# A token gather with the picks stationary, its rows copied and turned, in a mixture-of-experts layer

### Which function is being tuned?

```python
logits = jnp.dot(xf, w_router) + b_router
top_v, top_e = lax.top_k(logits, TOP_K)          # 4 of 32
gates = jax.nn.softmax(top_v, axis=-1)
...
xb = x_ext[tok]                                  # the tokens of one expert
gu = jnp.dot(xb, w_gate_up[e]) + b_gate_up[e]    # 1024 -> 2048
gate = jnp.minimum(gu[:, :D_FF], SWIGLU_LIMIT)
up = jnp.clip(gu[:, D_FF:], -SWIGLU_LIMIT, SWIGLU_LIMIT)
act = gate * jax.nn.sigmoid(SWIGLU_ALPHA * gate) * (up + 1.0)
y = jnp.dot(act, w_down[e]) + b_down[e]          # 1024 -> 1024
```

### Which lines change?

The gather makes `pick` stationary and moves x1 in two runs of 512 columns, which write the two halves of the partitions of bank 7. ScalarE copies that bank to SBUF, four transposes turn it back into bank 7, and VectorE's product with the gain reads that in another order. The gather stands behind both halves of the spread. The bias of the first expert is added ahead of the first gather, and the filler products in the router's tail are wide ones.

```diff
-WARM = (12, 2, 4, 2)
+WARM = (12, 2, 1, 1)
...
+            def gathered_rows(n, dst):            # ScalarE
+                act.wait_ge(gathered, n + 1)
+                act.activation(dst, bank[7][:, :], ACT.Copy).then_inc(xr_ready, 1)
+            gathered_rows(0, up_c)
...
                 sigmoid(n)
+                gathered_rows(n + 1, y_sb)
                 turned(n, act_t, bank[6])
...
-                return dve.tensor_tensor(xe_t, bank[7][:, :].rearrange("p (k n) -> p k n", k=KD),
-                                         g2_run[:, :].unsqueeze(2).broadcast_to([P, KD, CAP]), ALU.mult)
+                return dve.tensor_tensor(xe_t.rearrange("p (c b) n -> p c b n", c=2),
+                                         bank[7][:, :].rearrange("p (b c n) -> p c b n", b=4, c=2),
+                                         g2_run[:, :].rearrange("p (c b) -> p c b", c=2).unsqueeze(3).broadcast_to([P, 2, 4, CAP]),
+                                         ALU.mult)
...
-            keep_warm(WARM[2])
+            def keep_dense(n):
+                for _ in range(n):
+                    pe.matmul(bank[1][:, :], ones[:, :], xres[:, 0, 0:BANK], start=True, stop=True)
...
             def gather(n):
                 pe.wait_ge(picked, n + 1)
-                for k in range(KD):
-                    for t in range(T):
-                        q, j = k // RUN, k % RUN
-                        rows = xres[:, t, q * RUN * P:(q + 1) * RUN * P].rearrange("p (m j) -> p j m", j=RUN)[:, j, :]
-                        mm = pe.matmul(bank[7][:, k * CAP:(k + 1) * CAP], rows, pick[:, t, :],
-                                       start=(t == 0), stop=(t == T - 1))
+                for t in range(T):
+                    for c in range(2):
+                        mm = pe.matmul(bank[7][c * CAP:(c + 1) * CAP, :], pick[:, t, :], xres[:, t, c * BANK:(c + 1) * BANK],
+                                       start=(t == 0), stop=(t == T - 1), skip_group_check=True)
                 mm.then_inc(gathered, 1)
+            def turn_rows(n, src):
+                pe.wait_ge(xr_ready, n + 1)
+                runs = src.rearrange("p (q m j) -> p q j m", q=2, j=RUN)
+                for b in range(2 * RUN):
+                    mm = pe.transpose(bank[7][:, b * P:(b + 1) * P], runs[:, b // RUN, b % RUN, :], ident[:, :])
+                mm.then_inc(xr_turned, 1)
...
                 turn_slots(now, bank[6])
-                gather(now + 1)
-                if meanwhile:
-                    meanwhile(0)
-                    meanwhile(1)
-                else:
-                    spread(now - 1, tint(n - 1 if n else NE - 1), 0)
+                for t in range(T):
+                    if meanwhile:
+                        meanwhile(t)
+                    else:
+                        spread(now - 1, tint(n - 1 if n else NE - 1), t)
+                gather(now + 1)
                 turn_act(now, bank[6])
-                if not meanwhile:
-                    spread(now - 1, tint(n - 1 if n else NE - 1), 1)
+                turn_rows(now + 1, y_sb)
                 down(now, lap, n, round_no, act_t)
...
+            tinted(0, 0, 0, 0)
             gather(0)
+            turn_rows(0, up_c)
```

More of the change, by code:

```diff
@@ L350, in layer_kernel @@
         gathered = sem("gathered")
+        xr_ready = sem("xr_ready")
+        xr_turned = sem("xr_turned")
         xe_ready = sem("xe_ready")
@@ L745, in experts @@
                 sigmoid(base + n)
+                gathered_rows(base + n + 1, y_sb)
                 turned(base + n, act_t, bank[6])
@@ L756, in _ @@
                 with act.Fori(1, ROUNDS) as r:
+                    gathered_rows(r * NE, up_c)
                     experts(r * NE)
@@ L954, in _ @@
             turned_1(1)
+            dve.engine_nop().then_inc(gu_read, 1)
             for t in range(T):
@@ L990, in _ @@
             dve.tensor_reduce(pmax[:, :], pos[:, :, :], AX.XY, ALU.max).then_inc(pmax_ready, 1)
-            dve.engine_nop().then_inc(gu_read, 1)
             def gained():
-                return dve.tensor_tensor(xe_t, bank[7][:, :].rearrange("p (k n) -> p k n", k=KD),
-                                         g2_run[:, :].unsqueeze(2).broadcast_to([P, KD, CAP]), ALU.mult)
+                return dve.tensor_tensor(xe_t.rearrange("p (c b) n -> p c b n", c=2),
+                                         bank[7][:, :].rearrange("p (b c n) -> p c b n", b=4, c=2),
+                                         g2_run[:, :].rearrange("p (c b) -> p c b", c=2).unsqueeze(3).broadcast_to([P, 2, 4, CAP]),
+                                         ALU.mult)
             def expert(e, n, last=False):
@@ L1016, in expert @@
                 if not last:
-                    dve.wait_ge(gathered, n + 2)
+                    dve.wait_ge(xr_turned, n + 2)
                     gained().then_inc(xe_ready, 1)
             def experts(base, flagged=None):
-                dve.wait_ge(gathered, base + 1)
+                dve.wait_ge(xr_turned, base + 1)
                 dve.wait_ge(ld_g2, 16)
@@ L1318, in _ @@
             route(1, 1)
-            keep_warm(WARM[2])
+            def keep_dense(n):
+                for _ in range(n):
+                    pe.matmul(bank[1][:, :], ones[:, :], xres[:, 0, 0:BANK], start=True, stop=True)
             rank = bank[ACC[2]]
+            keep_dense(WARM[2])
             pe.wait_ge(mask_ready, 1)
@@ L1324, in _, with tinted @@
             pe.matmul(rank[:, NE:2 * NE], ones[:, :], mask[:, 0, :], start=True, stop=False)
-            keep_warm(WARM[3])
+            keep_dense(WARM[3])
             pe.wait_ge(mask_ready, 2)
             pe.matmul(rank[:, NE:2 * NE], before, mask[:, 1, :], start=False, stop=True).then_inc(ranks, 1)
+            def tinted(base, lap, n, round_no):
+                u = tint(n)
+                u_lap = TINT.count(u)
+                pe.wait_ge(gu_read, base + LAP * lap + n + 1)
+                pe.wait_ge(ld_brow[u], 16 * (TINT_LOADS[u] * round_no + u_lap * lap + tints_before(n)) + 16)
+                for i in range(4):
+                    h, c = i // 2, i % 2
+                    mm = pe.matmul(bank[h][c * CAP:(c + 1) * CAP, :], ones[32 * i:32 * i + 1, 0:CAP],
+                                   brow[32 * i:32 * i + 1, u, :], start=True, stop=False, skip_group_check=True)
+                mm.then_inc(brow_used, 1)
             def gather(n):
                 pe.wait_ge(picked, n + 1)
-                for k in range(KD):
-                    for t in range(T):
-                        q, j = k // RUN, k % RUN
-                        rows = xres[:, t, q * RUN * P:(q + 1) * RUN * P].rearrange("p (m j) -> p j m", j=RUN)[:, j, :]
-                        mm = pe.matmul(bank[7][:, k * CAP:(k + 1) * CAP], rows, pick[:, t, :],
-                                       start=(t == 0), stop=(t == T - 1))
-                mm.then_inc(gathered, 1)
+                for t in range(T):
+                    for c in range(2):
+                        mm = pe.matmul(bank[7][c * CAP:(c + 1) * CAP, :], pick[:, t, :], xres[:, t, c * BANK:(c + 1) * BANK],
+                                       start=(t == 0), stop=(t == T - 1), skip_group_check=True)
+                mm.then_inc(gathered, 1)
+            def turn_rows(n, src):
[4 more added lines that the diff above has]
+                mm.then_inc(xr_turned, 1)
             def start_sum(t):
@@ L1365, in spread @@
                     mm.then_inc(y_spread, 1)
[L1367 to L1377, removed]
             def gate_up(base, lap, n, round_no):
                 now = base + LAP * lap + n
-                tinted(base, lap, n, round_no)
+                if n:
+                    tinted(base, lap, n, round_no)
                 pe.wait_ge(xe_ready, now + 1)
@@ L1453, in last_two @@
                 turn_slots(now, bank[6])
+                for t in range(T):
+                    spread(now - 1, tint(n - 1), t)
                 gather(now + 1)
-                spread(now - 1, tint(n - 1), 0)
                 turn_act(now, bank[6])
-                spread(now - 1, tint(n - 1), 1)
+                turn_rows(now + 1, y_sb)
                 gate_up(base, 0, n + 1, round_no)
@@ L1468, in experts @@
             def experts(base, round_no, meanwhile=None):
-                if not meanwhile:
-                    pe.wait_ge(bank6_read, base + 1)
                 expert(base, 0, 0, round_no, meanwhile)
@@ L1490, in _ @@
                 with pe.Fori(1, ROUNDS) as r:
+                    pe.wait_ge(bank6_read, r * NE + 1)
+                    tinted(r * NE, 0, 0, r)
                     gather(r * NE)
+                    turn_rows(r * NE, up_c)
                     experts(r * NE, r)
```

### Where does the old version spend its time?

How to read it: one execution, slowest core, us unless ns; L and a number is a source line. 1 busy time by engine, 2 the same in 40 slices (tenths; PEclk the granted TensorE clock), 3 DMA queues, 4 the chain that set the end, 5 groups by cost and what they waited for, 6 DMA issues and landing times.

```text
span 1106.5 us, 13234 instructions
## 1 busy us (share of the span) xinstructions
PE 1095.8 (99%) x5427; PEld 487.2 (44%) x5427; DVE 191.7 (17%) x466; ACT 121.5 (11%) x260; POOL 5.2 (0%) x22
## 2 busy tenths in 40 slices
PE   9999999999999999999999999999999999999998
PEld 5755555344444444444444444433344444444442
DVE  2153331011111111111111111111111111111111
ACT  2034420000000000000000000000000000000000
POOL 1000000000000000000000000000000000000000
PEclk9999997899999999999999999999999999999999
DMA  9942695799999999999999999999999999999971
GB/s 348 348 184 77 264 386 229 307 423 429 428 429 428 427 429 428 428 428 427 429 428 429 428 427 428 429 429 427 429 427 429 429 427 428 428 427 429 426 328 40
DMA packets 40348, 424.52 MB, mean 384 GB/s; under 512 B 6336, under 2 KB 7400, under 8 KB 15496
## 3 DMA queue, kind: packets, MB, share of 16 engines
q1 hardware_dynamic: 40312, 424.23, 91.5%
q10 hardware_dynamic: 16, 0.00, 0.0%
HBM read 423.18 MB, written 1.05 MB: 383 GB/s over the span
## 4 chain that ended last, share of the span: by engine, by line
PE 99%; DVE 0%; ACT 0%; issue 0%; POOL 0%; DVEq 0%; POOLq 0%
PE bank L1392 40%; PE bank L1425 20%; PE bank L1336 11%; PE bank L1360 6%; PE bank L1081 5%; PE bank L1375 3%; PE bank L1267 3%; PE bank L1410 2%; PE bank L1103 1%; PE bank L1115 1%; PE bank L1401 1%; PE bank L1153 1%; PE bank L1061 1%; PE bank L1349 1%; PE bank L1249 0%; PE bank L1160 0%
## 5 line engine op out<-in xcount | busy, mean ns | idle before, releaser
L1392 PE MATMUL bank<-ring,xe_t 128*64 128x512 f32 x2048 | 448.8, 596 | 0.0
L1392 PEld LDWEIGHTS bank<-ring,xe_t 128*64 128x64 f32 x2048 | 144.8, 137 | 302.6 <-issue 302.6
L1425 PE MATMUL bank<-ring,late 128*64 128x512 f32 x992 | 221.9, 600 | 0.7 <-ACT late L720 0.7
L1008 DVE TENSOR_SCALAR gate_c<-bank 128x512 f32<-128x512 f32 x32 | 22.2, 693 | 732.0 <-PE bank L1392 732.0
L1425 PEld LDWEIGHTS bank<-ring,late 128*64 128x64 f32 x992 | 68.8, 138 | 148.2 <-issue 125.1
L1336 PE MATMUL bank<-pick,xres 128*128 128x64 f32 x1024 | 127.1, 284 | 0.9 <-DVE pick L977 0.9
L1336 PEld LDWEIGHTS bank<-pick,xres 128*128 128x128 f32 x1024 | 126.0, 200 | 1.0 <-DVE pick L977 1.0
L1360 PE MATMUL bank<-late,s_sb 64*128 64x512 f32 x256 | 71.7, 639 | 0.7 <-ACT late L726 0.7
L710 ACT ACTIVATE s_sb<-bank 128x256 f32<-128x256 f32 x32 | 12.3, 383 | 458.1 <-PE bank L1401 458.1
L1081 PE MATMUL bank<-ring 128*128 128x512 f32 x128 | 58.9, 600 | 0.2 <-issue 0.2
L726 ACT ACTIVATE late<-bank 128x512 f32<-128x512 f32 x32 | 19.1, 597 | 237.7 <-PE bank L1425 237.7
(11 more groups left out here) (189 smaller groups left out, 386.3 us busy)
## 6 DMA issues: line engine op xcount, KB each, us to landing
ring<-in_w_gate_up SPq DMA_DIRECT2D x128, 2048.0 KB, 20.9
ring<-in_w_down SPq DMA_DIRECT2D x63, 2048.0 KB, 17.6
ring<-in_w_in SPq DMA_DIRECT2D x5, 2048.0 KB, 16.0
ring<-in_w_out SPq DMA_DIRECT2D x2, 2048.0 KB, 10.4
ring<-in_w_in SPq DMA_DIRECT2D x2, 1024.0 KB, 8.8
ring<-in_w_down SPq DMA_DIRECT2D x2, 1024.0 KB, 28.6
ring<-in_attn_bias SPq DMA_DIRECT2D x1, 1536.0 KB, 19.1
xres<-in_x SPq DMA_DIRECT2D x2, 512.0 KB, 3.8
```

The source lines that it names most:

```text
L1008: dve.tensor_scalar(gate_c, bank[0][:, :], LIMIT, None, ALU.min).then_inc(gate_cut, 1)
L1392: mm = pe.matmul(bank[h][c * CAP:(c + 1) * CAP, :], xe_t[:, k, :], w[:, k % RUN, at:at + BANK], start=False, stop=(k == KD - 1), skip_grou ...
L1425: mm = pe.matmul(dst[c * CAP:(c + 1) * CAP, :], turned[:, at:at + CAP], w[:, k % DRUN, c * BANK:(c + 1) * BANK], start=(k == 0), stop=(k = ...
```

### How fast was the old version?

| | |
|---|---|
| time, median of 3 runs | 1110.2 us (1108.31 to 1110.48) |
| the profiled execution: its time, its span | 1108.35 us, 1106.5 us |
| busy: TensorE, VectorE, ScalarE | 1095.8, 191.7, 121.5 us |
| chain that ended last | TensorE 99% |
| gather, L1336, 1024 products of 64 columns | 127.1 us |
| gate and up, L1392 | 448.8 us |
| down, L1425 | 221.9 us (992 of them) |
| spread, L1360 | 71.7 us |
| first bias, L1375 | 35.7 us |
| turning the activation, L1410, 128 transposes | 24.3 us |
| ScalarE's copy of one bank of 512 columns | 0.597 us each |
| DMA, in the experts | 428 GB/s |

### What was predicted before the run?

TensorE, on 99% of the chain of waits, was taken as the bound until the weight loads end it. Of 34 us saved about 24 are kept; with 3 and 3 us from the router's tail, 30 us: 1080 us, 1070 to 1094.

### Faster or slower?

Run time went down by 2.8%.

The changed kernel takes 1078.66 us (median of 4 runs, 1074.96 to 1080.84) against 1109.26 us, a ratio of 0.972 with a 95% interval of 0.969 to 0.975: 30.6 us less. The profiled execution took 1080.84 us, with a span of 1079.0 us (1106.5 before).

The account below looks back on a forecast made before the run.

Parts of the forecast that it names:

- The gather's price: Gather in each expert: four products of 512 columns, partition halves overlapping, take 1.75 us where the old gather cost 3.81 us.
- The way to a slower kernel: Gather: its two halves don't overlap, 3.4 us of products, over 1 us more per expert, near 1140 us; slower 0.07.
- The transposes: Four transposes of the copied rows, before down: about 0.7 us, mostly filling a gap the second spread filled before.
- the prediction's 5.8 us from the slots to down: Each expert, slots to down: 5.8 us instead of 6.9, so 1.1 us an expert, 34 us over 31.
- What the loads leave of it: Expert weight loads: they end the kernel once the stock is used, so about 24 us of 34 is kept.
- a landed stock of some 22 us: End of kernel: weights' last bytes land near 1073 us, last down starts at 1095.79, allowing about 22 us.
- a little DMA time won back: First experts: some idle DMA time is won back, bringing the 22 us the stock allows to about 24 us.
- The router's tail: Stretch before the first expert: about 3 us from bias and shorter gather, 3 us more from the clock.
- 3 us for the bias and the shorter gather: Router's tail: the bias moved ahead and the shorter gather start the first expert about 3 us earlier.
- 3 us for the clock: Router's tail: if denser work partly holds up the 1.2 GHz clock, 3 us come back and DMA starts earlier.
- 24 and 6 us: Whole kernel: about 24 us kept from the experts' rounds, 3 and 3 us from the router's tail, together 30 us.

### Why the prediction came out at the right time, with some steps off

The main cause of the 30.6 us: the new gather, with the order around it, makes each expert's round on TensorE 1.29 us shorter (28.80 to 27.51 us), until the expert weights, 29.4 us for each at 428 GB/s, set the end. With the gather part alone the kernel took 1081.41 us, 27.2 us less than the 1108.59 us of the kernel before beside it. Some 3 us of that go with TensorE's clock: at 0.991, the one mean granted clock that executions of both met, it is 24.4 us (1081.92 against 1106.28 to 1106.36 us).

**The gather's price.** The prediction put the new gather at 1.75 us on the ground that the two partition halves overlap, as gate and up's do. It measured 1.86 us for four products, 0.47 us each, where the old gather took 3.81 us for 16 products. (A product is two instructions here, so the 1024 of L1336 are 512 products.) The old one was held by its weight loads, as far as the profile's page shows: they fill 126.0 of its 127.1 us. The new one has a quarter of them, and they take 16.0 us:

```profile
L1336 PE MATMUL bank<-pick,xres 128*128 128x64 f32 x1024 | 127.1, 284 | 0.9 <-DVE pick L977 0.9
L1336 PEld LDWEIGHTS bank<-pick,xres 128*128 128x128 f32 x1024 | 126.0, 200 | 1.0 <-DVE pick L977 1.0
...
L1363 PE MATMUL bank<-xres,pick 128*64 128x512 f32 x256 | 65.3, 633 | 0.0
...
L1363 PEld LDWEIGHTS bank<-xres,pick 128*64 128x64 f32 x256 | 16.0, 140 | 44.7 <-issue 43.1
```

The way to a slower kernel, halves that don't overlap and 1140 us, didn't occur. Its price was too high besides: 3.4 us in place of 1.75 turns the 5.8 us that the prediction had from the slots to down into 7.45, 0.55 us more than before, which is some 17 us in all and not 30. The Trainium skill's page "TensorEngine Tiling (Array Packing)", section "Key Properties", says that different tiles of the array can execute products in parallel; the trace agrees, with 0.47 us for a product with half the array's columns against 0.92 us for a float32 product of the same width over all of them (two instructions of 0.46 us, 58.9 us over 128 of them in the profile before).

**The transposes.** The four transposes that turn the copied rows back were put at 0.7 us and mostly hidden; they measured 0.67 us. The term built on them was mis-sized: the prediction's 5.8 us from the slots to down comes out only if the 1.74 us from the activation's turn to down stay as they were, as a floor that the copy of the turned activation sets. In the kernel before, the copy of the activation had ended at 606.17 us (605.57 + 0.60), and down started only at 606.52, as the second half of the spread stood ahead of it in TensorE's order. The distance is 1.44 us now, the activation's turn and the transposes one after the other, and down starts 0.05 us after the copy's end (608.41 us, against 607.76 + 0.60). So the transposes do lie in time that the copy takes anyway, and a round saved 1.29 us and not 1.1, 40 us over 31 experts and not 34.

**What the loads leave of it.** The prediction kept about 24 us, from a landed stock of some 22 us and a little DMA time won back. The mechanism held: rounds stay at 27.5 us until about 770 us and then stretch to 29.5 us. Doing the transposes twice, 15 us more of TensorE's time, cost nothing (1076.79 us). Leaving out a quarter of gate and up's columns in the loads gave 1060.55 us, about what the changed kernel's span comes to with its stretched rounds put back to 27.5 us (1079.0 less some 18 us, an estimate from its rounds).

The two sizes were off. From the end of the loads to the end of the span it is 14.3 us instead of 33.7, so 19.4 us of stock were used and not 22, as the last down starts 3.6 us after the loads' end (1068.28 us, 1064.7). And the loads ended 8.1 us earlier, 6.6 us with the gather part alone, where about 2 us had been put on the gather. The larger part of that is the time from 202 to 208 us, in which the loads stood still before. There the clock matters: in the traces of the two kernels with the old gather it was at 1.2 GHz for about 10 us within the first expert, in those of the four kernels with the new one for about 3 us or not at all. Over whole executions its mean was 0.986 to 0.991 in twelve of the kernel before and 0.991 to 0.997 in four with the gather part alone. What keeps it up is not shown.

The Trainium skill's page "DMA: Bandwidth & Descriptors", section "Where 436 GB/s comes from", puts the ceiling of the port fabric at 435 GB/s. The 428 GB/s that the traces of both kernels hold for over 800 us lie just under it and move with neither kernel. The same section names about 358 GB/s as what binds transfers between HBM and SBUF; these loads come from HBM and ran above that, and the measurement decides.

**The router's tail.** The prediction gave it 3 us for the bias and the shorter gather, and 3 us for the clock. This step failed on top of the gather. By itself, with the old gather, the tail gained 6.5 us (1102.13 us); beside the new gather it moved 1081.41 to 1078.66 us, 2.7 us, with intervals that overlap (0.971 to 0.9766 and 0.969 to 0.9751). Most of it goes with the clock. At the same mean granted clock of an execution, the gather part alone and the whole change take the same time: 1080.9 and 1080.84 us at 0.993, 1077.53 against 1078.1 and 1079.22 us at 0.997. With the old gather, at 0.989, the tail is worth some 1 us: 1106.98 and 1107.26 us, against 1107.68 to 1108.68 without it. In the profiled execution the first gate and up started at 172.81 us for 173.54 before, 0.7 us earlier and not 3. The timeline of the changed kernel shows why:

```profile
162.86 2.05 PE L1335 MATMUL bank<-xres,ones 128*128 128x512 f32 x2
...
164.71 0.47 PE L1344 MATMUL bank<-sig_g,s_sb 128*128 128x32 f32 x2
...
165.11 1.99 PE L1354 MATMUL bank<-brow,ones 1*64 1x512 f32 x8
...
167.02 3.56 PE L1363 MATMUL bank<-xres,pick 128*64 128x512 f32 x8
```

At the lower clock the wide filler (L1335) takes twice as long and the last rank product (L1344) stands behind it: 164.71 us, against 162.86 us before, where the clock was still up. The fair comparison is the gather part alone, with the old fillers and the old place of the bias, whose clock had fallen by then as well:

```profile
164.12 0.47 PE L1345 MATMUL bank<-sig_g,s_sb 128*128 128x32 f32 x2
...
165.48 3.68 PE L1364 MATMUL bank<-xres,pick 128*64 128x512 f32 x8 [0.89 <-DVE pick L988]
```

So at the lower clock the wide filler holds the rank product back by 0.6 us, and with the bias in its way too the first gather starts at 167.02 us and not at 165.48. Where the clock held (the transposes done twice, up to there the same code but for these), the filler took 1.10 us and the first gate and up started at 168.96 us. So the total came out right by luck in part. Its terms, 24 and 6 us, were nearer to 27 and 3 with the parts put back alone; at equal clock, by these few executions, the gather is worth the 24, the bias next to nothing, and the clock the rest, some twice the 3 us that it was given. Kernels with the tail did run at a higher mean clock: with the old gather 0.989 to 0.997 in nine executions, against 0.986 to 0.991 in the twelve without it; with the new one 0.993 to 1.000 in four, against 0.991 to 0.997 in four. Whether the wide fillers or the earlier bias have a share in that stays open: the same tail ran at 0.55 in one execution and at 1.00 in another (164 to 171 us).

### What carries over to other kernels?

Where an engine is busy all the time and the loads are almost as long, reckon both: the engine's saving is kept only until the landed stock is used up, so the last load's landing, the time from there to the end and the loads' idle time at the start bound what a faster engine can bring. To prove such a bound, add work to the engine (it should be free) and take bytes from the loads (that should pay). A product with small moving operands behind full weight loads can be cheaper with its operands swapped, even when a copy and a few transposes must put the layout right, if those fall into time in which the engine would have waited anyway. And before a few microseconds are credited to a part, executions at the same granted clock should be compared.

### What was not expected?

The clock in the router's tail differs between executions of the same instructions (0.55 and 1.00 from 164 to 171 us), and moves the first gate and up by 3.85 us (172.81 and 168.96); the spans of these two executions, 1079.0 and 1074.3 us, differ by 4.7 us. A filler meant to keep TensorE busy costs time of its own once the clock is down, as its 2.05 us ahead of the rank product show (1.20 us for the small ones at that clock).
